# Differential-attention tiles finished by VectorE and GpSimd, four at a time, in place of a ScalarE and VectorE chain

**Trace summary.** How to read it: one execution, slowest core, us unless ns; L and a number is a source line. 1 busy time by engine, 2 the same in 40 slices (tenths; PEclk the granted TensorE clock), 3 DMA queues, 4 the chain that set the end, 5 groups by cost and what they waited for, 6 DMA issues and landing times.

```text
span 2552.9 us, 45786 instructions; the slowest of 8 cores (2519.2 to 2552.9 us)
## 1 busy us (share of the span) xinstructions
PE 2373.1 (93%) x17145; PEld 1308.6 (51%) x17376; DVE 1415.6 (55%) x2950; ACT 1416.8 (55%) x2394; POOL 289.2 (11%) x541
## 2 busy tenths in 40 slices
PE   5899999989998999999999989998799989999998
PEld 3566666654444444444456666665444444444443
DVE  6888888883348332233148878897533561222212
ACT  5889889982237551254249889997622471112111
POOL 1211212120000000000012122221100000000000
PEclk9999999989999999999999999998699999999999
DMA  6689797785227874354247979887842476543422
GB/s 174 103 142 142 124 151 130 133 141 112 38 47 240 185 146 106 99 112 91 79 87 135 152 114 148 136 142 112 148 71 38 125 209 120 99 111 89 82 50 91
DMA packets 516726, 303.38 MB, mean 119 GB/s; under 512 B 461082, under 2 KB 473116, under 8 KB 510620
## 3 DMA queue, kind: packets, MB, share of 16 engines
q1 hardware_dynamic: 477740, 202.38, 38.1%
q0 software_dynamic: 38768, 98.06, 23.0%
HBM read 233.26 MB, written 33.55 MB: 105 GB/s over the span
## 4 chain that ended last, share of the span: by engine, by line
PE 69%; DMA 11%; ACT 7%; DVE 6%; issue 5%; SPq 2%; POOL 0%; DVEq 0%; ACTq 0%; POOLq 0%
PE ps L1270 23%; PE ps L1285 12%; PE ps L1205 9%; PE ps L1062 6%; PE ps L1117 5%; PE ps L1087 5%; PE ps L1224 4%; DMA probt<-prob 3%; PE ps L1128 3%; ACT prob L1370 3%; DMA xin<-x 2%; DMA qk<-c_bias 2%; PE ps L1176 2%; DVE srow L1593 1%; SPq L1875 1%
## 5 line engine op out<-in xcount | busy, mean ns | idle before, releaser
L1270 PE MATMUL ps<-reg,wgu 128*128 128x512 bf16 x2756 | 611.5, 380 | 3.8 <-DMA wgu<-w_gate_up 0.6
L1270 PEld LDWEIGHTS ps<-reg,wgu 128*128 128x128 bf16 x2816 | 275.2, 98 | 329.7 <-issue 5.1
L1370 ACT ACTIVATE prob<-srow,negmax 128x1664 bf16<-128x1664 f32 (+14 forms) x296 | 405.6, 1386 | 17.5 <-DMA probt<-prob 8.9
L1062 PE MATMUL ps<-qk 80*128 80x512 bf16 (+3 forms) x1280 | 371.5, 363 | 42.5 <-DVE srow L1593 29.7
L1593 DVE TENSOR_SCALAR_CACHE_REDUCE srow<-ps 128x1024 f32<-128x1024 f32 (+7 forms) x340 | 376.5, 1109 | 53.3 <-PE ps L1062 27.9
L1723 DVE TENSOR_TENSOR actT<-ps,sg 128x512 bf16<-128x512 f32 x176 | 121.8, 692 | 410.7 <-PE ps L1270 395.8
L1454 ACT ACTIVATE sg<-ps 128x512 f32<-128x512 f32 x176 | 105.2, 598 | 372.0 <-PE ps L1270 371.8
L1285 PE MATMUL ps<-Wd,actT 128*128 128x512 bf16 x1377 | 303.9, 379 | 5.5 <-DVE actT L1723 3.9
L1117 PE MATMUL ps<-reg,wsl 128*128 128x512 bf16 x930 | 264.4, 383 | 9.3 <-ACT probt L1340 1.6
L1087 PE MATMUL ps<-vv,probt 128*128 128x65 bf16 (+1 forms) x3800 | 237.2, 213 | 22.0 <-DMA probt<-prob 19.9
L1087 PEld LDWEIGHTS ps<-vv,probt 128*128 128x128 bf16 x3800 | 205.8, 101 | 66.9 <-DMA probt<-prob 28.3
(11 more groups left out here) (116 smaller groups left out, 2913.9 us busy)
## 6 DMA issues: line engine op xcount, KB each, us to landing
wgu<-w_gate_up POOLq DMA_DIRECT2D x44, 1024.0 KB, 10.1
xin<-x SPq DMA_DIRECT2D x51, 512.0 KB, 5.5
x1s<-tst SPq DMA_DIRECT2D x32, 512.0 KB, 3.9
xin<-x1s SPq DMA_DIRECT2D x32, 512.0 KB, 4.2
y<-tst SPq DMA_DIRECT2D x32, 512.0 KB, 2.9
wm<-w_merge POOLq DMA_DIRECT2D x48, 256.0 KB, 4.7
wsl<-w_groups POOLq DMA_DIRECT2D x90, 128.0 KB, 4.5
Wd<-w_down POOLq DMA_DIRECT2D x22, 512.0 KB, 12.4
```

The costliest lines, as they stand in the source:

```text
L1062: ins = e.matmul(ps[:, bank, 0:c1 - c0], lhsT=q[0:80, qt * 128:(qt + 1) * 128], rhs=kx[0:80, c0:c1], start=True, stop=not diagonal)
L1270: ins = e.matmul(ps[:, b0 + up, :], lhsT=wg[:, kc, w0:w0 + 128], rhs=h2T[:, kc, cs], start=(kc == 0), stop=(kc == 7))
L1370: ins = e.activation(out=prob_slot(seq, r)[:, 0:r.width], in_=SROW[r.cls][r.s_slot][:, 0:r.width], func=AF.Exp, scale=-1.0, bias=NM[:, r.i ...
```

**Starting point.**

- time, median of 3: 2535.79 us (2535.28 to 2542.28)
- the profiled execution, span of its slowest core (core 2): 2552.9 us
- spans of the eight cores: 2519.2 to 2552.9 us
- TensorE, matmuls: 2373.1 us (93%)
- VectorE: 1415.6 us (55%)
- ScalarE: 1416.8 us (55%)
- GpSimd: 289.2 us (11%)

**Reference program.**

```python
def probs(q, k):
    qc = lax.dynamic_slice_in_dim(q, t0, QB, axis=2)
    logits = jnp.einsum('bhqd,bhkd->bhqk', qc, k).astype(jnp.float32) * scale + bias[None]
    return jax.nn.softmax(jnp.where(causal, logits, NEG), axis=-1)
a = probs(q1, k1) - lam * probs(q2, k2)
return jnp.einsum('bhqk,bhke->bhqe', a.astype(v.dtype), v)
...
yb = diff_attention(dq[:, :, 0], dq[:, :, 1], dk[:, :, 0], dk[:, :, 1], dv, lam, diff_slopes)
yb = rms_norm(yb, diff_subln_g[l], SUBLN_EPS) * (1.0 - lam_init)
```

**Patch.** For every differential tile VectorE takes both reciprocals and scales both maps, PSUM to SBUF, with one operation; that frees the accumulator. ScalarE has no part in it any more. GpSimd multiplies map 1 by -lambda, adds the maps, squares, sums the squares by halving seven times, adds epsilon, raises to the power -0.5, and multiplies by the gain (scaled once per sequence by 0.8 * sqrt(128)) and by the row scale, four tiles at a time. The intermediate ring keeps 8 tiles, now two maps each. The scheduler has new steps and durations, and new tuned parameters, so that the order on all engines is new, and the share of transposed rows copied by ScalarE too.

```diff
-    PLACES = {True: (0.021, 0.79, 1.069, 0.581, -0.961, -3.737, 3.163, 2.632, 0.778, 1.325),
-              False: (0.045, 0.815, 0.812, 0.657, 0.106, 4.44, 9.074, 4.448, 1.145, 1.107)}
+    PLACES = {True: (0.183, 0.85, 1.017, 0.415, -0.961, 4.834, 2.945, 0.851, 1.218),
+              False: (0.053, 0.837, 0.821, 0.803, 0.227, 13.882, 0.937, 1.061, 1.119)}
...
-        elif k == "fs":
-            done["acc", step[1]] = done[step] = self.run_for(eng, t, 0.39) + self.SEM
-        elif k == "fu":
-            done[step] = self.run_for(eng, t, 0.37) + self.SEM
+            done["acc", step[1]] = done[step] = self.run_for(eng, t, 0.66 if is_diff(step[1] // 16) else 0.53) + self.SEM
...
-        elif k == "fb":
-            done[step] = self.run_for(eng, t, 1.6) + self.SEM
+        elif k == "fj":
+            done[step] = self.run_for(eng, t, 6.0) + self.SEM
         elif k == "fy":
-            done[step] = self.run_for(eng, t, 1.5) + self.SEM
+            done[step] = self.run_for(eng, t, 3.0) + self.SEM
...
-        def first_map(seq, tile):
-            n = tiles_before(seq, tile, True)
-            if n >= 2:
-                e.wait_ge(s_dfin, n - 1)
-            ins = e.activation(out=dU[n % 2][:], in_=ps[:, 4 + tile % 2, 1:129], func=AF.Copy)
...
-        def diff_scales(seq, f8):
...
-            for t in range(2):
-                ins = e.activation(out=dSQ[:, t, :], in_=dY[:, (2 * f + t) % 8, :], func=AF.Square,
-                                   scale=RLD[:, (2 * f + t) % 8, 0:1], accum_out=dSS[f % 2][:, t:t + 1])
...
         def diff_tile(seq, tile):
             n = tiles_before(seq, tile, True)
-            ins = e.scalar_tensor_tensor(out=dY[:, n % 8, :], in0=ps[:, 4 + tile % 2, 130:258],
-                                         scalar=rho[n % 2][:, 0:1], in1=dU[n % 2][:], op0=ALU.mult, op1=ALU.add)
-            ins._wait_ge(s_du, n + 1)
+            if n >= 8:
+                e.wait_ge(s_dy, 2 * (n // 4) - 2)
+            reciprocals(seq, tile)
+            maps = ps[:, 4 + tile % 2, 0:258].rearrange("p (m d) -> p m d", m=2)
+            ins = e.tensor_tensor(out=dU[:, n % 8, :, :], in0=maps[:, :, 1:129],
+                                  in1=rl[tile % 2][:].unsqueeze(2).to_broadcast([128, 2, 128]), op=ALU.mult)
+            ins._wait_ge(s_rl, NTILES * seq + tile + 1)
             ins.then_inc(s_dfin, 1)
...
+        def diff_sums(seq, f4):
+            f = 16 * seq + f4
+            s0 = (4 * f) % 8
+            y, sq = dU[:, s0:s0 + 4, 0, :], dU[:, s0:s0 + 4, 1, :]
+            if f == 0:
+                e.wait_ge(s_lam, 3)
+            ins = e.tensor_scalar(out=sq, in0=sq, scalar1=neglam[:, 0:1], scalar2=None, op0=ALU.mult)
+            ins._wait_ge(s_dfin, 4 * f + 4)
+            ins.then_inc(s_dj, 1)
+            ins = e.tensor_tensor(out=y, in0=y, in1=sq, op=ALU.add)
+            ins._wait_ge(s_dj, 10 * f + 1)
+            ins.then_inc(s_dj, 1)
+            ins = e.tensor_tensor(out=sq, in0=y, in1=y, op=ALU.mult)
+            ins._wait_ge(s_dj, 10 * f + 2)
+            ins.then_inc(s_dj, 1)
+            for i in range(7):
+                h = 64 >> i
+                out = sq[:, :, 0:h] if h > 1 else dSS[f % 2][:].unsqueeze(2)
+                ins = e.tensor_tensor(out=out, in0=sq[:, :, 0:h], in1=sq[:, :, h:2 * h], op=ALU.add)
+                ins._wait_ge(s_dj, 10 * f + 3 + i)
+                ins.then_inc(s_dj, 1)
...
-            ins = e.tensor_tensor(out=dYG[c % 2][:], in0=dY[:, s0:s0 + 2, :],
-                                  in1=gsub[:].unsqueeze(1).to_broadcast([128, 2, 128]), op=ALU.mult)
...
+            ins = e.tensor_scalar(out=dSS[f % 2][:], in0=dSS[f % 2][:], scalar1=128e-5, scalar2=None, op0=ALU.add)
+            ins._wait_ge(s_dj, 10 * f + 10)
             ins.then_inc(s_dg, 1)
...
+            ins = e.tensor_tensor(out=dSS[f % 2][:], in0=dSS[f % 2][:], in1=power[:, 0:1].to_broadcast([128, 4]),
+                                  op=ALU.pow)
...
+            e.tensor_tensor(out=y, in0=y, in1=gsub[:].unsqueeze(1).to_broadcast([128, 4, 128]),
+                            op=ALU.mult).then_inc(s_dg, 1)
+            for i in range(2):
+                q0, q1 = PLAN[seq].qts[g][4 * c + 2 * i:4 * c + 2 * i + 2]
+                ins = e.tensor_tensor(out=YG[g % 2][:, q0:q1 + 1:q1 - q0, :], in0=y[:, 2 * i:2 * i + 2, :],
+                                      in1=dSS[f % 2][:, 2 * i:2 * i + 2].unsqueeze(2).to_broadcast([128, 2, 128]),
+                                      op=ALU.mult)
```

More of the change, by code:

```diff
@@ L251, in __init__ @@
         self.first = first
-        (self.QK_FROM, self.QK_TO, self.V_TO, self.MASKS_AT, self.AGE, self.FB, self.TR_RANK, self.PV_RANK, tr_diff,
+        (self.QK_FROM, self.QK_TO, self.V_TO, self.MASKS_AT, self.AGE, self.TR_RANK, self.PV_RANK, tr_diff,
          tr_block) = self.PLACES[first]
@@ L310, in make_queues @@
         q["fr"] = [(0, ("fr", t)) for t in range(NTILES)]
-        q["fu"] = [(0, ("fu", t)) for t in range(NTILES) if is_diff(t // 16)]
-        q["fs"] = [(0, ("fs", t)) for t in range(NTILES) if is_diff(t // 16)]
         q["mv"] = [(0, ("mv", kind, g, c)) for g in range(1, 8) for c in range(4) for kind in "qk"]
-        q["fb"] = [(0, ("fb", f)) for f in range(32)]
-        q["fy"] = [(0, ("fy", f)) for f in range(32)]
+        q["fj"] = [(0, ("fj", f)) for f in range(16)]
+        q["fy"] = [(0, ("fy", f)) for f in range(16)]
         q["yt"] = []
@@ L346, in make_queues @@
         self.queues = q
-        self.kinds = {"pe": ("s", "p", "tr", "gate", "nt", "proj"), "dve": ("fr", "fs", "fifo", "nd", "hs", "lam", "d"),
-                      "act": ("fu", "x", "fb", "fifo", "na"), "pool": ("wl", "ones", "bias", "mv", "fy"), "sp": ("t", "yt")}
+        self.kinds = {"pe": ("s", "p", "tr", "gate", "nt", "proj"), "dve": ("fr", "fifo", "nd", "hs", "lam", "d"), "act": ("x", "fifo", "na"),
+                      "pool": ("wl", "ones", "bias", "mv", "fj", "fy"), "sp": ("t", "yt")}
         if first:
@@ L402, in needs @@
             if is_diff(g):
-                f = (t // 32 * 16 + t % 16) // 2
-                out += ([("fy", f - 4)] if f >= 4 else []) + ([("lam",)] if self.first else [])
+                f = (t // 32 * 16 + t % 16) // 4
+                out += [("fy", f - 2)] if f >= 2 else []
             return out
@@ L407, in needs @@
             return [step[1:]]
[L408 to L415, removed]
+        if kind == "fj":
             f = step[1]
-            return [("fs", 32 * (f // 8) + 2 * (f % 8) + 1)] + ([("fy", f - 4)] if f >= 4 else [])
+            return [("acc", 32 * (f // 4) + 4 * (f % 4) + 3)] + ([("lam",)] if self.first else [])
         if kind == "fy":
             f = step[1]
-            out = [("fb", f)]
-            if f % 8 == 0 and f >= 8:
-                out += [("yt", 2 * (f // 8) - 2, b) for b in range(4)]
+            out = [("fj", f)]
+            if f % 4 == 0 and f >= 4:
+                out += [("yt", 2 * (f // 4) - 2, b) for b in range(4)]
             return out
@@ L426, in needs @@
             need = self.y_ready(g, b)
-            return [("fy", 8 * (g // 2) + need // 2)] if is_diff(g) else [("acc", 16 * g + need)]
+            return [("fy", 4 * (g // 2) + need // 4)] if is_diff(g) else [("acc", 16 * g + need)]
         if kind in PARTS:
@@ L512, in rank @@
         if eng == "dve":
-            return {"fr": 6, "fs": 5, "fifo": 7, "nd": 8, "hs": 0.5, "lam": 0.4, "d": 3}[kind]
+            return {"fr": 6, "fifo": 7, "nd": 8, "hs": 0.5, "lam": 0.4, "d": 3}[kind]
         if eng == "act":
@@ L516, in rank @@
                 return 9
-            return {"fu": 8, "x": 6, "fb": self.FB, "fifo": 4, "na": 8.5}[kind]
+            return {"x": 6, "fifo": 4, "na": 8.5}[kind]
         return -t
@@ L714, in build @@
     epsD = ar.alloc("epsD", [128, 1], F32)
-    epsS = ar.alloc("epsS", [128, 1], F32)
-    ln08 = ar.alloc("ln08", [128, 1], F32)
     neglam = ar.alloc("neglam", [128, 1], F32)
@@ L767, in build @@
           "small": [ar.alloc("probt", [128, 8, 128], BF16) for _ in range(2)]}
-    dY = ar.alloc("dY", [128, 8, 128], F32)
-    dYG = [ar.alloc("dYG", [128, 2, 128], F32) for _ in range(2)]
+    dU = ar.alloc("dU", [128, 8, 2, 128], F32)
     YG = [ar.alloc("yg", [128, 16, 128], BF16) for _ in range(2)]
@@ L776, in build @@
     rl = [ar.alloc("rl", [128, 2], F32) for _ in range(2)]
[L777 to L783, removed]
+    dSS = [ar.alloc("dSS", [128, 4], F32) for _ in range(2)]
+    power = ar.alloc("power", [128, 1], F32)
     assert ar.mark() <= wgu_mark, ar.mark()
@@ L860, in build @@
     s_bfin = sem("block_tiles_normalised")
[L861 to L866, removed]
+    s_gs = sem("subln_gain_scaled")
+    s_dfin = sem("diff_maps_scaled")
+    s_dj = sem("diff_sums_of_squares")
+    s_dg = sem("diff_scales_and_gains")
     s_dy = sem("diff_outputs")
@@ L1308, in program_act @@
     def program_act(e):
-        e.wait_ge(s_cset, 3)
+        e.wait_ge(s_cset, 1)
         def norm_scale(seq, k):
```

(68 more changed lines are left out.)

**Predicted.** In attention no engine has much room; TensorE leads and loses some 95 us to waits passing through all others. From 2535.8 us, minus 24 for ScalarE's relief, plus 4 for GpSimd's long operations: about 2516 us, range 2488 to 2543.

**Outcome.** The edit cost 1.5% of the run time.

| | before | changed |
|---|---|---|
| time, median | 2539.03 us (2535.28 to 2562.23) | 2590.36 us (2584.59 to 2723.25) |
| spans of the cores in the profiled execution | 2519.2 to 2552.9 us | 2554.0 to 2590.8 us |
| ratio to before | | 1.0151, 95% interval 1.009 to 1.0211 |
| first logits to first branch product, sequence one, median of the cores | 550.9 us | 586.0 us |
| the same, sequence two | 524.5 us | 536.3 us |

What follows compares the result with a forecast made beforehand.

Steps and rivals of the forecast that it cites:

- ScalarE's relief: In attention, ScalarE loses map 0's copy, squares and accumulator reads, 108 us for both sequences; counted as 24 us won.
- GpSimd's long operations: In GpSimd's queue they stand ahead of the q and k moves and bias loads; a loss of about 4 us.
- a quarter of TensorE's waits: Over both attention stages TensorE loses some 95 us to waits; ScalarE's relief wins back a quarter, 24 us.
- the Ln and Exp that were called small: On ScalarE in attention, small operations also taken away, on top of the 108 us, with no size given.
- a little lighter: VectorE in attention swaps the ratio and 345 ns join for one product of twice the columns; slightly less work expected.
- Near 9 us: GpSimd's time for four differential tiles: four 512-column operations at 1.3 us, two 256-column at 0.6, halving sum, small ones.
- the halving sum: Part of GpSimd's block for four tiles, summing the squares; put at about 2.3 us.
- 290 us of blocks are hidden under 520 us of differential groups: GpSimd's 32 blocks, about 290 us, fit under differential groups, where it is idle most of the time.
- The strongest way to the other side: At 14 group changes, delayed loads or a full ring cost 2 to 3 us each; about 2560 us; slower: chance 0.13.
- The ring of eight tiles: Between VectorE and GpSimd it fills and VectorE waits, an alternative to delayed loads, 2 to 3 us per group change.

**Why the prediction was wrong.**

It said 2516 us, in a range of 2488 to 2543, with 0.74 for faster; measured were 2590.36 us, 1.5% slower (1.009 to 1.0211). The sum had two terms: a gain of 24 us by ScalarE's relief, and a loss of 4 us by GpSimd's long operations. The second failed.

**The main cause.** GpSimd finishes four differential tiles in one block that lasts 10.9 us on the chip, in one in-order queue with the DMA issues of the q/k halves and the bias rows of the next group. They wait behind the blocks, and with them the next group's logits and masks. With GpSimd's operations cut to one column of each tile, so that a block takes 4.8 us, and the build-time order kept, the kernel took 2516.0 us (ratio to before 0.9885), 2.7% or about 68 us less by the ratios. With all of GpSimd's work kept but these DMAs issued by ScalarE, it took 2547.11 us (1.0028), and that kernel also pays for ScalarE's issues: the 4.8 us blocks with the same issues took 2542.17 us (1.0002), 26 us more than without. So once these DMAs are out of GpSimd's queue, long blocks cost 0.26% over short ones, and not 2.7%. SyncE's queue, where the transposes of finished outputs wait for a block with the probability rows behind them, carries a smaller part at most (2569.8 us, 1.0102, with that wait gone, an interval that overlaps the changed kernel's; 0.1% is left between long and short blocks with both queues opened). Some 25 us of the difference are TensorE's matmuls themselves: 2387.3 us at a mean granted clock of 0.963, and 2361.9 us at 0.973 with the 4.8 us blocks.

**ScalarE's relief, put at 24 us,** agrees in size with what was measured, but was not measured by itself. The kernel with the 4.8 us blocks is 1.15% under before, 29 us, interval 22 to 36, and holds besides the relief the new order and parameters, VectorE's lighter work and the accumulator that comes free sooner. The share of a quarter of TensorE's waits that the prediction took had no working behind it, so that the size came out may be luck. ScalarE's busy time fell by 98 us (1416.8 to 1318.4). The operations taken from it sum to more, 108 us for the copies, squares and accumulator reads and another 38 for the Ln and Exp that were called small (9.5 us each a sequence): ScalarE's operations overlap in part, and its busy time counts an overlap once. From the other side, an estimated 83 us of ScalarE's time added by 112 DMA issues cost 26 to 30 us, so here a microsecond of ScalarE in attention is worth about a third of one.

**VectorE "a little lighter"** was right: the page shows 1402.3 us for 1415.6, and the product of both maps takes 425 ns where the join took 345 and the ratio 278.

**"Near 9 us" for a block** was too low, as it takes 10.9, and this is where the step began to fail. The four operations of 512 columns were put at 5.2 us and took 5.2, by luck: the product with -lambda takes 1.59 us and the square 1.04. Too low were the halving sum, 2.8 us with its gaps for 2.3, the power of four columns, which takes 1.04 us, and the gaps of some 0.1 us between operations that depend on each other. The estimate came to the same 9.0 us that the scheduler counts.

**"I take off about 4 us for GpSimd's long operations"** is the step that failed: it should have been about 70 us, and the 4 us had no working of their own. The argument was one of shares, that 290 us of blocks are hidden under 520 us of differential groups. The share did stay low (20% of the span), but the queue is not served evenly. Two of a differential group's four blocks run one right after the other (366.5 to 391.1 us in the third such group, on the chain that ended last all the while), among the moves of the next group, which have to be out before that group can start. The bias rows then left 7.1 to 10.3 us after the last q/k copy in odd groups of sequence one, for 3.3 to 5.0 us before, and GpSimd rose from 0% to 9% of the chain.

**The loss is not in step with the block's length.** With the product with -lambda cut to one column and the power made a product, a block took 8.8 us, just under the 9.0 for which the order was built, and cost nothing that can be measured over one of 4.8 us (2518.07 against 2516.0 us, 0.2% by the ratios); 2.1 us more cost 2.45%. But the scheduler's short count is only a part of that. With the order built anew for 7.2 and 4.1 us, a little over what the two parts of a block take, and nothing else changed, the kernel ran in 2557.05 us (1.0042): 1.1% came back and 1.4% over the 8.8 us block stayed. That rest is either the length itself or parameters that were tuned for the other durations, and the runs do not tell these apart.

**The strongest way to the other side** named this mechanism, loads delayed at each group's start, but with 2 to 3 us at 14 changes and 2560 us. The delay of the bias rows is up to 5.6 us, and sits in the eight changes out of a differential group. The ring of eight tiles, the other half of that sentence, was no cause: VectorE waited 4.5 us for it in all.

The Trainium skill's GPSIMD Engine Reference, "Engine selection", puts two-input elementwise work on GpSimd at about twice VectorE's time. The trace agrees in size: a 128x256 f32 product takes 737 ns there (before), and VectorE's product of both maps, of the same shape, 425 ns. The same table calls one-input work "roughly line-rate"; here the measurement decides otherwise, as the 512-column product with a per-partition scalar takes 1586 ns and is the slowest operation of the block.

The Trainium skill's Perfetto Trace Analysis, "Tensor Engine Instruction (MATMUL, LD_WEIGHTS)", notes that ScalarE, VectorE and GpSimd are strict FIFO. The trace agrees: the group's last q/k copy is done at 385.2 us, and its move goes out at 391.11 us, where the block ends.

**What to carry to other kernels.**

An engine that issues other engines' DMAs is not free because its busy share is low: before giving it long work, look at what stands behind that work in its queue and when it must be out. Where an order is fixed at build time, measure every new step's real duration, dependent gaps and odd operations like a power included, before tuning. Here 2 us more in a block of 9 turned a gain of 1% into a loss of 1.5%, and mending the counts alone gave back 1.1%. To see what relief of one engine is worth, cut the work that was moved, and time the rest.

**What the chip showed unexpectedly.**

- A power of 128x4 elements on GpSimd takes 1042 ns, and a plain operation of that size 200 to 240 ns.
- On GpSimd a 512-column f32 product with a per-partition scalar takes 1586 ns, an add of two tiles 1269 ns, and a tile times itself 1039 ns.
- A DMA that ScalarE issues right after its own copy delays its next activation by 0.74 us: it waits for the copy to be done, then the issue takes 0.49 us. 112 of them, with 14 issues of bias rows, cost the kernel 1.2%.
